# Hyena convolution: the transform at odd frequencies in four phases of time, by half the channels, with product and inverses in one stage

## The edit

The transform is taken at the odd frequencies of a length of 4096 (512 of them, of which 256 come from matmuls, in two blocks `j`, and the rest from sums and differences), with the time steps in four phases `r`. The two directions' filter weights are added and subtracted before the taps are made. The work goes by halves `h` of 256 channels, in 20 units (`ZK`), on two PSUM tiles, and everything from the first transform to the last output is one stage. GpSimd takes one of the products and the preparation of gate and skip. In the filter stage an addition of the readout goes from GpSimd to VectorE. The 15 idle matmuls between the old stages are gone.

```diff
-        z = st.sb("z", [P, 4, 2, HW])
-        Fm = [st.sb(f"F{b}", [P, 4, 2, 2, P]) for b in range(2)]
+        z = st.sb("z", [P, 2, 4, HW])
+        Fm = st.sb("F", [P, 2, 10, 2, P])
         rk = st.sb("rk", [P, 2, HW])
-        Kn = st.sb("Kn", [1, 2, HW])
-        f_in = [st.sem(f"f_in{b}") for b in range(2)]
+        f_in = [st.sem(f"f_in{j}") for j in range(2)]
         with Stage(nc, "hyp") as sr:
-            plus = sr.sb("plus", [P, LT, 2 * HW], side="right")
-            minus = sr.sb("minus", [P, LT, 2 * HW], side="right")
-            hyena_filters(nc, ap, HID, HX, z, plus, minus, rk, Kn, Fm, f_in, FE, YS, O)
-            KS = st.sb("KS", [P, 4, 4, HW])
-            Y = st.sb("Y", [P, 4, 4, HW])
-            zs = st.sb("zs", [P, 4, HW])
-            t0 = st.sb("t0", [P, 2, HW])
-            t1 = st.sb("t1", [P, 2, HW])
-            od = [st.sb(f"od{b}", [P, HW]) for b in range(2)]
-            work = (zs, t0, t1, od)
-            hyena_spectra(nc, ap, z, KS, Y, Fm, f_in, plus, minus, Kn, rk, work)
-        hyena_convolve(nc, ap, HX, z, KS, Y, rk, Fm, f_in, work, O)
-def hyena_filters(nc, ap, HID, HX, z, plus, minus, rk, Kn, Fm, f_in, FE, Y, O):
+            pm = sr.sb("pm", [P, 2, 2, 2, LT, HALF], side="right")
+            hyena_filters(nc, ap, HID, HX, z, pm, rk, Fm, f_in, FE, YS, O)
+            hyena_transforms(nc, ap, HX, z, pm, rk, Fm, f_in, O)
...
+                        mm = pe.matmul(pn[:, o * HW:(o + 1) * HW], ones[:, :], sq[n % 2][:, 0, o * HW:(o + 1) * HW], start=(n == 0), stop=(n == LT - 1))
+                    mm.then_inc(sums, 1)
...
+                    for s in range(2):
+                        i = 2 * n + s
+                        if n == 0:
+                            pe.wait_ge(combined, s + 1)
+                        if i >= 3:
+                            pe.wait_ge(tapped, i - 2)
+                        for o in range(2):
+                            mm = pe.matmul(pk[i % 3][:, o * HW:(o + 1) * HW], hid[:, n * P:(n + 1) * P], wc[:, s, o * HW:(o + 1) * HW], start=True, stop=True)
+                        mm.then_inc(taps_mm, 1)
+                    if n >= 2:
+                        sum_squares(n - 2)
+                sum_squares(LT - 2)
...
-                def sums_of(m):
-                    pool.wait_ge(y_in[m % 2], 32 * (m // 2 + 1))
-                    pool.tensor_tensor(yy[:, m, :], yy[:, m, :], y1[m % 2][:, :], ALU.add).then_inc(added, 1)
+                def pairs_of(m):
...
+                dve.wait_ge(small_in, 48)
+                for s, op in enumerate((ALU.add, ALU.subtract)):
+                    dve.tensor_tensor(wc[:, s, :], w3[:, 0:2 * HW], w3[:, 2 * HW:4 * HW], op).then_inc(combined, 1)
...
+                    dve.wait_ge(y_in[m % 2], 32 * (m // 2 + 1))
+                    dve.tensor_tensor(yy[:, m, :], yy[:, m, :], y1[m % 2][:, :], ALU.add).then_inc(added, 1)
...
+                def join(n):
+                    dve.wait_ge(squared, 2 * n + 2)
+                    dve.tensor_tensor(sq[n % 2][:, 0, :], sq[n % 2][:, 0, :], sq[n % 2][:, 1, :], ALU.add).then_inc(joined, 1)
...
+                    w = win[n % 2][:, :].rearrange("p (h d) -> p h d", h=2).unsqueeze(1).to_broadcast([P, 2, 2, HALF])
+                    for s in range(2):
+                        i = 2 * n + s
+                        dve.wait_ge(taps_mm, i + 1)
+                        dve.tensor_tensor(pm[:, s, :, :, n, :], pair(pk[i % 3][:, :]), w, ALU.mult).then_inc(tapped, 1)
                     if n == 0:
-                        link(dve.tensor_tensor(taps[0:1, 0:2, :], taps[0:1, 0:2, :], taps[0:1, 2:4, :], ALU.add))
-                        link(dve.memset(taps[0:1, 2:4, :], 0.0))
-                    f = taps[:, 0:2, :].rearrange("p a d -> p (a d)")
-                    b = taps[:, 2:4, :].rearrange("p a d -> p (a d)")
-                    dve.tensor_tensor(plus[:, n, :], f, b, ALU.add).then_inc(seq, 1)
-                    link.n += 1
-                    dve.tensor_tensor(minus[:, n, :], f, b, ALU.subtract).then_inc(taps_out, 1)
-                    dve.wait_ge(taps_out, n + 1)
-                    dve.wait_ge(seq, link.n)
-                    if n == 0:
+                        dve.wait_ge(tapped, 2)
+                        dve.tensor_copy(pm[0:1, 1, :, :, 0, :], pm[0:1, 0, :, :, 0, :]).then_inc(mirrored, 1)
...
+ZK = [("z", 0, 0), ("k0", 0, 0), ("z", 0, 1), ("k0", 0, 1), ("z", 1, 0), ("k0", 1, 0), ("z", 1, 1), ("k0", 1, 1), ("k1", 0, 0), ("k1", 0, 1),
+      ("back", 0, 0), ("back", 1, 0), ("z", 0, 0), ("z", 0, 1), ("k1", 1, 0), ("k1", 1, 1), ("z", 1, 0), ("z", 1, 1), ("back", 0, 1), ("back", 1, 1)]
...
+def hyena_transforms(nc, ap, HX, z, pm, rk, Fm, f_in, O):
...
+                sp.wait_ge(made, 32)
+                for q in range(2):
+                    sp.dma_start(G[:, q, :, :, :, :], ap["idft"][q]).then_inc(g_in[q], 16)
+                for h in range(2):
+                    sp.wait_ge(z_out, 4 * h + 4)
+                    load_x(1, h)
...
+                def z_group(to, h, j):
+                    for b, r in ((1, 2), (3, 3), (0, 0), (2, 1)):
+                        for cs in range(2):
+                            for q in range(2):
+                                mm = pe.matmul(to[:, b, cs, :], Fm[:, j, 2 * r + cs, q, :], z[:, q, r, hs(h)], start=(q == 0), stop=(q == 1))
+                        mm.then_inc(made, 1)
+                def k_group(to, o, h, j):
+                    for b, halves in ((1, (((4, 0, 2),), ((5, 1, 2),))), (0, (((0, 0, 0),), ((1, 1, 0),))),
+                                      (2, (((2, 0, 1), (6, 0, 3)), ((3, 1, 1), (7, 1, 3)))), (3, (((7, 0, 3), (8, 0, 1)), ((2, 1, 1), (9, 1, 3))))):
+                        for cs, parts in enumerate(halves):
+                            for i, (blk, sign, r) in enumerate(parts):
+                                for q in range(2):
+                                    mm = pe.matmul(to[:, b, cs, :], Fm[:, j, blk, q, :], pm[:, sign, o, h, 4 * q + r, :],
+                                                   start=(i == 0 and q == 0), stop=(i == len(parts) - 1 and q == 1))
+                        mm.then_inc(made, 1)
+                def back_group(to, h):
+                    for b in range(4):
                         for e in range(2):
+                            q, r = b // 2, 2 * (b % 2) + e
+                            for j in range(2):
+                                for cs in range(2):
+                                    mm = pe.matmul(to[:, b, e, :], G[:, q, r, j, cs, :], Y[:, j, r, cs, hs(h)], start=(j == 0 and cs == 0), stop=(j == 1 and cs == 1))
+                        mm.then_inc(made, 1)
+                for n, (what, h, a) in enumerate(ZK):
+                    if n < 4 and what == "z":
+                        pe.wait_ge(f_in[a], 16)
+                    if n >= 2:
+                        pe.wait_ge(taken, n - 1)
+                    if what == "z":
+                        if n > 6 and a == 0:
+                            pe.wait_ge(z_out, 4 * h + 4)
+                        z_group(bank[n % 2], h, a)
+                    elif what == "back":
+                        if n == 10:
+                            for q in range(2):
+                                pe.wait_ge(g_in[q], 16)
+                        pe.wait_ge(y_ready, 4 * a + 2 * h + 2)
+                        back_group(bank[n % 2], h)
+                    else:
+                        k_group(bank[n % 2], int(what[1]), h, a)
...
+                for u, n in enumerate(unit):
+                    act.wait_ge(made, 4 * n + 1)
+                    if u >= 2:
+                        act.wait_ge(spread, u - 1)
+                    nc.scalar.copy(even[u % 2][:, 1, :, :], bank[n % 2][:, 1, :, :]).then_inc(copied, 1)
+                    if ZK[n][0] == "z":
+                        act.wait_ge(made, 4 * n + 2)
+                        nc.scalar.copy(third[z_unit.index(n) % 2][:, :, :], bank[n % 2][:, 3, :, :]).then_inc(copied, 1)
...
+                def cross(i, K):
+                    pool.wait_ge(first, i + 1)
+                    pool.tensor_tensor(Z[:, 0, :, :], Z[:, 0, :, :], K[:, 1, :, :], ALU.mult).then_inc(crossed, 1)
...
+                def keep(o, h):
+                    pool.wait_ge(made, 4 * last_z[o, h] + 4)
+                    link(pool.tensor_tensor(steps(z, h), steps(z, h), both(skip, o, h), ALU.mult))
+                    link(pool.tensor_tensor(steps(z, h), steps(z, h), steps(x, h), ALU.mult))
+                def scale(o, h):
+                    link(pool.tensor_tensor(steps(x, h), steps(x, h), both(rk, o, h), ALU.mult))
+                    pool.sem_inc(prepared, 1)
...
+                cross(0, K0)
+                cross(1, K0)
+                cross(2, K0)
+                gate(0, 0)
+                keep(0, 0)
+                cross(3, K0)
+                scale(0, 0)
+                gate(0, 1)
+                keep(0, 1)
+                scale(0, 1)
+                cross(4, K1[0][0])
```

(207 more changed lines are left out.)

197 lines of the change are left out of this document (33 added, 164 removed).

## What the kernel has to compute

```python
def hyena_filters(L, w1, b1, w2, b2, w3, b3):
    ...
    taps = (hid @ w3 + b3).reshape(L, 2, HY_ORDER, HY_WIDTH)
    ...
    taps = taps * window[:, None, None, :]
    fwd, bwd = taps[:, 0], taps[:, 1]
    kern = jnp.concatenate([fwd[:1] + bwd[:1], fwd[1:], jnp.zeros_like(fwd[:1]), bwd[:0:-1]], axis=0)
    kern = kern.astype(jnp.float32)
    return kern * lax.rsqrt(jnp.sum(kern * kern, axis=0, keepdims=True))

def fft_long_conv(z, kern, skip):
    L = z.shape[1]
    zf = jnp.fft.rfft(z.astype(jnp.float32), n=2 * L, axis=1)
    kf = jnp.fft.rfft(kern, n=2 * L, axis=0)
    y = jnp.fft.irfft(zf * kf[None], n=2 * L, axis=1)[:, :L]
    return (y + z * skip).astype(z.dtype)

def hyena_operator(u, short_taps, kern, skip):
    v, x1, x2 = split_cols(centred_conv3(u, short_taps), (HY_WIDTH, HY_WIDTH, HY_WIDTH))
    z = v
    for o, gate in enumerate((x1, x2)):
        z = gate * fft_long_conv(z, kern[:, o], skip[o])
    return z
```

## Where the time went without the edit

| what | value |
| --- | --- |
| time, median of 3 runs | 4369.76 us (4368.75 to 4371.63) |
| span of the profiled execution | 4373.1 us |
| TensorE matmul busy, whole span | 4006.2 us (92%) |
| VectorE busy, whole span | 1793.8 us (41%) |
| GpSimd busy, whole span | 687.3 us (16%) |
| first matmul of `hys` on the signal starts | 2516.60 us |
| first inverse matmul of `inv` starts | 2691.94 us |
| first transfer of the next stage is issued | 2863.59 us |

### One profiled run, no edit

How to read it: one execution, slowest core, us unless ns; L and a number is a source line. 1 busy time by engine, 2 the same in 40 slices (tenths; PEclk the granted TensorE clock), 3 DMA queues, 4 the chain that set the end, 5 groups by cost and what they waited for, 6 DMA issues and landing times. The chain is left out here.

```text
span 4373.1 us, 83873 instructions
## 1 busy us (share of the span) xinstructions
PE 4006.2 (92%) x35140; PEld 3268.1 (75%) x35140; DVE 1793.8 (41%) x3271; ACT 1455.5 (33%) x3118; POOL 687.3 (16%) x549
## 2 busy tenths in 40 slices
PE   8999899998999996699998899988978899999998
PEld 2789888776889993589998344467975677888886
DVE  3323344555532117545554644754124362111234
ACT  2111177555521115433332500043124652212133
POOL 0000064100100491233332700010000000000001
PEclk9999999999999997799999799999988999999999
DMA  8223453102423476522222502152242231111121
GB/s 345 74 94 119 116 98 82 34 19 78 168 75 98 152 242 225 172 49 69 70 63 54 188 21 82 39 198 82 87 150 84 80 121 49 49 50 50 34 91 72
DMA packets 291297, 439.84 MB, mean 101 GB/s; under 512 B 76980, under 2 KB 210708, under 8 KB 286399
## 3 DMA queue, kind: packets, MB, share of 16 engines
q1 hardware_dynamic: 290664, 429.81, 31.0%
q10 hardware_dynamic: 288, 5.07, 0.3%
HBM read 315.76 MB, written 124.03 MB: 101 GB/s over the span
## 5 line engine op out<-in xcount | busy, mean ns | idle before, releaser
L416 PE MATMUL g_acc<-g_wh,l_x_high 128*128 128x320 f32 (+5 forms) x1824 | 590.0, 323 | 12.2 <-DVE g_o L464 6.8
L416 PE MATMUL g_acc<-g_wh,l_x_low 128*128 128x320 f32 (+5 forms) x1824 | 588.7, 323 | 0.0
L416 PE MATMUL g_acc<-g_wl,l_x_high 128*128 128x320 f32 (+5 forms) x1824 | 588.7, 323 | 0.0
L416 PEld LDWEIGHTS g_acc<-g_wh,l_x_high 128*128 128x128 f32 x1824 | 345.4, 189 | 18.9 <-DVE g_o L464 7.1
L416 PEld LDWEIGHTS g_acc<-g_wl,l_x_high 128*128 128x128 f32 x1824 | 345.6, 189 | 2.8
L416 PEld LDWEIGHTS g_acc<-g_wh,l_x_low 128*128 128x128 f32 x1824 | 345.2, 189 | 2.3
L440 ACT COPY g_o<-g_acc 128x320 f32<-128x320 f32 (+6 forms) x120 | 54.5, 454 | 768.3 <-PE g_acc L416 744.6
L464 DVE COPY g_o<-g_acc 128x320 f32<-128x320 f32 (+6 forms) x120 | 62.6, 524 | 576.2 <-PE g_acc L416 543.9
L3223 PE MATMUL ffi_acc<-l4a_x_high,ffi_wh 128*128 128x512 f32 x704 | 274.0, 389 | 0.9 <-DVE ffi_wl L54 0.9
L3223 PE MATMUL ffi_acc<-l4a_x_high,ffi_wl 128*128 128x512 f32 x704 | 273.9, 389 | 0.0
L3223 PE MATMUL ffi_acc<-l4a_x_low,ffi_wh 128*128 128x512 f32 x704 | 273.9, 389 | 0.0
(11 more groups left out here) (537 smaller groups left out, 9275.5 us busy)
## 6 DMA issues: line engine op xcount, KB each, us to landing
scan_F<-s_FE SPq DMA_DIRECT2D x160, 192.0 KB, 3.9
s_FE<-feat_f SPq DMA_DIRECT2D x10, 2304.0 KB, 7.8
l4a_first_w<-in_w_ffn_in SPq DMA_DIRECT2D x44, 512.0 KB, 3.8
g_cu<-s_U SPq DMA_DIRECT2D x24, 768.0 KB, 5.4
pj_o<-s_O SPq DMA_DIRECT2D x26, 512.0 KB, 4.5
front_w<-in_attn_ada_w SPq DMA_DIRECT2D x8, 1536.0 KB, 11.1
front_w<-in_rec_ada_w SPq DMA_DIRECT2D x8, 1536.0 KB, 13.0
g_wr<-in_w_ffn_out SPq DMA_DIRECT2D x44, 256.0 KB, 2.7
```

Of the source, the lines that this page charges most:

```text
L416: mm = pe.matmul(acc[r][:, 0:it["n"]], left, right, start=(k == 0 and q == 0), stop=(k == kt - 1 and q == 2))
```

## Forecast, written ahead of the run

The convolution was taken as TensorE-bound, VectorE becoming longer in places. The stage falls from 344 to 244 us (100 less), filter stage 3 less, 5 given back for the clock: 98 us less, 4272 us, range 4246 to 4302.

## Timing with the edit

Faster: a run takes 1.3% less time than it did.

The kernel took 4315.12 us (median of 4 runs, 4311.74 to 4318.77) against 4369.26 us for the kernel before in the same comparison: a ratio of 0.9874, 95% interval 0.9861 to 0.9887, 54 us less. Forecast were 4272 us, 98 us less, with a range of 4246 to 4302; the measured time lies 13 us above its end. Direction right, size nearly twice too large.

The account below looks back on a forecast made before the run.

Parts of the forecast that it names:

- the price of GpSimd beside VectorE: Transform stage: VectorE slows while GpSimd multiplies beside it; 17 us added to 227 us, making 244 us.
- GpSimd's own work in the stage: Transform stage: GpSimd multiplies beside VectorE for some 75 us in all.
- the stage without that price: First transform to last output, followed through the waits: about 227 us, before 17 us for GpSimd beside VectorE.
- the cost of half-width matmuls: Stage's TensorE matmuls: 0.22 us per 256 columns, not limited by weight loading; 28 groups of 7.0 us, 196 us.
- VectorE as the longer side: Stage, in places: VectorE needs 21 us for each of the first four rounds, TensorE 17.5.
- the filter stage: Loses a GpSimd addition and two VectorE operations per block, partly behind transfers: 3 us less.
- The granted clock: TensorE's clock falls in its new gaps: 5 us given back.
- The strongest way to the other side: Two PSUM buffers and the three-engine product chain serialise the stage: some 435 us, kernel 4455 us; held very unlikely.
- unfoldings and products: VectorE's work in the serialised-stage case: 205 us, standing wholly behind 196 us of matmuls.
- the prediction's own prices: VectorE per round: unfolding z 5.3 us, unfolding a filter 3.9, a product 11.8; 21 us together.

Follow-up runs that it names:

- the four other kernels: Changed kernel with: twelve large GpSimd multiplications left out, 4265.63 us; cross product on VectorE, 4312.40; all GpSimd stage work on VectorE, 4267.90; half the filter-transform matmuls left out, 4307.43.

## Afterwards

### Why the prediction was right and wrong

The main cause of the measured outcome: the change takes 160 of 384 full-width f32 matmuls away, about 140 us of TensorE's time (160 x 0.88 us; TensorE's busy time in the stage fell from 338 to 205 us), and with it makes VectorE the limit of the stage, and VectorE there stands 68 us behind GpSimd instructions, each of which keeps it from running until it ends. So only 54 us of the kernel are gained. With all of GpSimd's work of the stage moved to VectorE it took 4267.90 us, 104 us under the kernel before (4371.55 us in the same comparison).

- **Wrong, and the step that failed: the price of GpSimd beside VectorE, put at 17 us, was 68.** The prediction held against it two rows from before, of 1336 and 2018 ns, and read them as a VectorE that slows; how it got from them to 17 us it doesn't say. They don't show a slower engine but a waiting one: of the eight instructions with a mean of 2018 ns six take 2.28 us, the undisturbed 1.22 and the 1.06 that remained of a GpSimd instruction of 1.27 us. What is lost is the length of the GpSimd instruction, and the change brings instructions of 2048 elements with 4.4 us of their own. Twelve of them and eight of 2.2 us stretch VectorE's 1.22 us to 5.4 and 3.4 us. Leaving the twelve out gave back 49 us. GpSimd's own work in the stage was forecast well, some 75 us against 70 (12 x 4.37 and 8 x 2.2): what the prediction missed is that nearly all of it is lost to VectorE.
- That is what the Trainium skill states in "SBUF — State Buffer", section "Who interferes with whom": only one port pair is contended, and it is an exclusive lock; a VectorE instruction with two SBUF inputs contends for it with a GpSimd instruction that reads SBUF. The traces agree, and here the lock held for GpSimd's whole instruction: a VectorE instruction of 1024 elements ends 1.08 or 1.09 us after GpSimd's, whether that one has 4.37 us of its own or 2.2, and not at a fixed ratio.
- The Trainium skill, "GPSIMD Engine Reference", section "3.1 Elementwise — side-by-side cycle accounting", has 4497 ns on GpSimd and 2293 ns on VectorE for a two-input addition of 2048 f32 elements. The traces agree closely, here for multiplications: 4.37 us of its own for GpSimd, and 2293 ns once the multiplication was moved to VectorE.
- **Right within a few us: the stage without that price.** Followed through its waits, without an itemised sum, it was put at 227 us. Measured were 295.2 us, of which 67.7 are VectorE's extra length, which leaves 227.5. That is a subtraction, good if each of these microseconds lengthened the stage; with the twelve large multiplications left out, the stage took 243.5 us to its last output, 17 of them VectorE's remaining extra length, which leaves 226. Both figures hold what the lower clock cost, for which the prediction gave back 5 us on top of its 227, so that the agreement to the microsecond is luck.
- **Right: the cost of half-width matmuls.** 24 matmuls of 256 columns took 10.52 us, the 0.22 us a record that were forecast; weight loads set no other limit.
- **Right: VectorE as the longer side.** With half of the filter transforms' matmuls left out, 42 us of them, the kernel was only 8 us faster. With the twelve large multiplications left out TensorE still waited for VectorE in six places, 1 to 16 us each.
- **Off by some 3 to 5 us: the filter stage.** 3 us were forecast, the first transform begins 8.1 us earlier (2508.52 against 2516.60). Of that, 1.5 us lie ahead of the stage: the last store of the recurrence's result was issued by 2390.66 instead of 2392.12. Counted from there the first transform came 6.6 us sooner, and 6.3 to 7.9 sooner in the profiles of the four other kernels with the same filter stage. GpSimd's last addition there ends at 2504.24 instead of 2513.44, 9.2 us earlier, with an addition a block moved from it to VectorE. Whether that move or the shorter tap chain brings it was not tried.
- **The granted clock**, for which 5 us were given back, did fall: 0.73 to 0.83 in stretches with TensorE gaps. Matmul groups behind the gaps took 1.5 to 2 us longer (15.49 and 15.75 against 13.98 us for the same number). Over the stage it was 0.86 against 0.99, and TensorE was busy 205 us there where the forecast had 196 for its matmuls. How much of these 9 us lay on the way to the last output was not separated.
- The strongest way to the other side, a serialised stage of 435 us, did not occur: with all of GpSimd's work moved to VectorE, TensorE's gaps were 2, 2, 8 and 14 us in four places where they had been 12, 18, 20 and 28. Its sum was also too high: unfoldings and products, put at 205 us, come to 168 by the prediction's own prices (eight times 21), to 190 with the outputs, and its 4455 us should have been some 5 us more even so. Nothing in the forecast hangs on either.

The sum of the measured parts, from the two profiles: 48.4 us in the stage (343.6 to 295.2), 8.1 ahead of it, 1.7 behind it: 58.2 us, the difference of the two spans. The medians over runs differ by 54. From the 98 us forecast, 51 go for the lock; some 5 come back in and ahead of the filter stage, 5 for the clock, which the 227 us already held, and 2 behind the stage, which makes 59.

### What to carry to other kernels

In these traces work given to GpSimd was free for VectorE where VectorE had one input in PSUM or waited anyway; beside instructions with two inputs in SBUF it cost VectorE nearly the GpSimd instruction's whole length, which was about twice what VectorE itself needed. So price such a move as serial work, look for the GpSimd instruction with the longest own time, and check what VectorE is doing just then. When the busiest engine's work is cut by nearly half, schedule the next one by instruction: here that came within a few us of the stage without the lock, and a price borrowed from short GpSimd instructions (1.27 us) spoiled it for long ones (4.4 us).

### What the runs showed of the hardware

- The exclusion goes by operands. Before the change four VectorE instructions with one input in PSUM ran beside GpSimd instructions at full speed (2.47 us for four of 512 elements, each 0.69 us alone), while a VectorE instruction with both inputs in SBUF, and GpSimd's next ones, waited for each other:

```profile
2493.23 1.60 POOL L2254 TENSOR_TENSOR hyf_yy<-hyf_yy,hyf_fv 128x512 f32<-128x512 f32 x1
2493.62 2.47 DVE L2325 TENSOR_TENSOR hyf_taps<-hyf_pk,hyf_win 128x512 f32<-128x512 f32 x4
...
2496.46 2.12 POOL L2252 TENSOR_TENSOR hyf_yy<-hyf_yy,hyf_cst 128x512 f32<-128x512 f32 x1
2497.39 2.28 DVE L2335 TENSOR_TENSOR hyp_minus<-hyf_taps 128x1024 f32<-128x1024 f32 x1
```

- Both engines' records include the time locked out, so a busy share doesn't show it: VectorE reads 77.57 us busy of 80, of which some 30 are the waiting of eight instructions. The shortest and the longest of a line show it (1225 and 5429 ns for the same instruction).
- With a queue of GpSimd instructions the engines alternated, one each, in every such stretch of the changed kernel: a VectorE instruction of 512 elements, 0.69 us alone, was locked out for 4.2 us just like one of 1024:

```profile
2621.07 5.36 POOL L2493 TENSOR_TENSOR hy_z<-hy_z,hyt_x 128x2048 f32<-128x2048 f32 x1
2622.10 4.87 DVE L2571 TENSOR_TENSOR hyt_Z<-hyt_YR 128x512 f32<-128x512 f32 x1
```

- In the stage, TensorE was granted 0.99 of its clock before, the upper of its two levels (2.4 GHz) almost throughout, with hardly a gap, and 0.86 after; it was 0.93 with the twelve large multiplications left out, and 0.79 with half of the filter transforms' matmuls left out, where its gaps were longest.
